# Loading the value weights from half way through the last wide projection

**Profile.** The page is one execution under the profiler, slowest core; times in us unless marked ns, Lnnn a source line. Parts: engine busy times, 40 slices in busy tenths (PEclk is TensorE's granted clock), DMA queues, the critical chain, the costliest instruction groups (busy, mean ns, idle before and its releaser), DMA issues.

```text
span 377.0 us, 6215 instructions; the slowest of 8 cores (372.3 to 377.0 us)
## 1 busy us (share of the span) xinstructions
PE 362.9 (96%) x2402; PEld 313.4 (83%) x2402; DVE 242.2 (64%) x422; ACT 211.3 (56%) x343; POOL 89.0 (24%) x73
## 2 busy tenths in 40 slices
PE   4999999998999999999999999999999999999993
PEld 4767877767678899899899798899898888889982
DVE  3992398799994999623163112333579888888584
ACT  4891667789899639603014020424358676666554
POOL 2159000002110000590008676692420000000000
PEclk9699999999999999999999999999999999999998
DMA  7992550515135613850199999907999999999401
GB/s 213 285 315 80 187 206 0 169 56 173 51 106 174 223 57 112 265 186 6 52 285 313 332 343 340 339 7 254 289 320 321 314 321 339 328 337 319 150 0 56
DMA packets 22476, 77.50 MB, mean 206 GB/s; under 512 B 2672, under 2 KB 3504, under 8 KB 22320
## 3 DMA queue, kind: packets, MB, share of 16 engines
q1 hardware_dynamic: 21296, 73.70, 59.4%
q10 hardware_dynamic: 1152, 3.41, 2.9%
HBM read 76.58 MB, written 0.52 MB: 205 GB/s over the span
## 4 chain that ended last, share of the span: by engine, by line
PE 70%; DVE 10%; DMA 6%; ACT 6%; POOL 5%; issue 2%; SPq 0%; DVEq 0%; POOLq 0%; ACTq 0%
PE ps L594 21%; PE ps L1060 8%; PE ps L680 6%; PE ps L1097 6%; PE ps L810 6%; DMA raw_h<-wstream 4%; PE ps L604 4%; PE ps L584 4%; PE ps L959 4%; POOL w_lo L519 3%; DVE w_lo L1425 2%; DVE lru_xc L1525 2%; DMA raw_own<-wstream 2%; PE ps L641 1%; POOL w_hi L514 1%
## 5 line engine op out<-in xcount | busy, mean ns | idle before, releaser
L514 POOL TENSOR_SCALAR w_hi<-raw_own 128x1024 fp32r<-128x1024 f32 x12 | 13.9, 1162 | 112.4 <-DVE lru_ix L1548 54.2
L1425 DVE TENSOR_TENSOR w_lo<-raw_own,w_hi 128x1024 fp32r<-128x1024 f32 x27 | 32.4, 1216 | 0.7 <-ACT w_hi L1139 0.7
L1139 ACT ACTIVATE w_hi<-raw_own 128x1024 fp32r<-128x1024 f32 x23 | 23.9, 1054 | 3.4 <-PE ps L1060 2.1
L594 PEld LDWEIGHTS ps<-ht,raw_early 128*128 128x128 f32 x208 | 24.6, 190 | 0.6
L594 PE MATMUL ps<-ht,raw_early 128*128 128x130 f32 x208 | 24.9, 274 | 0.0
L604 PE MATMUL ps<-a_hi,w_hi 128*128 128x512 f32 x64 | 21.0, 409 | 0.0
L594 PEld LDWEIGHTS ps<-h_own,raw_own 128*128 128x128 f32 x160 | 18.5, 190 | 2.8 <-issue 2.8
L604 PE MATMUL ps<-a_lo,w_hi 128*128 128x512 f32 x64 | 19.9, 391 | 0.0
L604 PE MATMUL ps<-a_hi,w_lo 128*128 128x512 f32 x64 | 19.8, 390 | 0.0
L1060 PE MATMUL ps<-w_hi,ht_hi 128*128 128x512 f32 (+1 forms) x48 | 19.5, 407 | 0.0
L594 PE MATMUL ps<-h_own,raw_own 128*128 128x130 f32 x160 | 19.3, 277 | 0.0
(11 more groups left out here) (294 smaller groups left out, 1018.7 us busy)
## 6 DMA issues: line engine op xcount, KB each, us to landing
raw_own<-wstream SPq DMA_DIRECT2D x52, 512.0 KB, 7.4
raw_early<-wstream SPq DMA_DIRECT2D x28, 512.0 KB, 9.2
raw_h<-wstream SPq DMA_DIRECT2D x26, 512.0 KB, 8.9
raw_gla<-wstream SPq DMA_DIRECT2D x14, 512.0 KB, 9.6
x<-xT SPq DMA_DIRECT2D x7, 512.0 KB, 11.0
raw_own<-xtok SPq DMA_DIRECT2D x7, 512.0 KB, 4.8
raw_h<-wstream ACTq DMA_DIRECT2D x4, 512.0 KB, 7.4
mem_raw<-memT SPq DMA_DIRECT2D x1, 1024.0 KB, 6.0
```

The lines of the kernel that those rows point to most:

```text
L514: pool.tensor_scalar(w_hi[:, i % SPLIT, :], raw(n)[:, :], 1.0, 1.0, ALU.mult, ALU.mult).then_inc(s_hi["pool"], 1)
L594: mm = pe.matmul(out, w[:, k * P:(k + 1) * P], rhs(k), start=(i == 0), stop=(i == KT - 1))
L1139: act.activation(w_hi[:, i % SPLIT, :], raw(n)[:, :], ACT.Identity).then_inc(s_hi["act"], 1)
L1425: dve.tensor_tensor(w_lo[:, i % SPLIT, :], raw(n)[:, :], w_hi[:, i % SPLIT, :].bitcast(F32), ALU.subtract).then_inc(s_lo["dve"], 1)
```

**Timings so far.**

- median of 3 runs: 377.79 us (377.71 to 379.33)
- the profiled execution: 378.82 us
- span of its slowest core: 377.0 us (cores: 372.3 to 377.0)
- TensorE matmuls busy: 362.9 us (96%)
- VectorE busy: 242.2 us (64%)
- ScalarE busy: 211.3 us (56%)
- moved by DMA: 77.50 MB, mean 206 GB/s

**Reference program.**

```python
h = _rmsnorm(x, g_mix[l])                       # 1024 tokens x 1024 channels
u = h @ w_in[l]
q, k, v, og, gk_lr, xr, xg = jnp.split(u, offsets, axis=-1)
glog = jax.nn.log_sigmoid((gk_lr @ w_gk[l]) + b_gk[l]) / GLA_GATE_NORMALIZER
o = _gla(qh, kh, vh, gh)                        # state over chunks, keys of all tokens before
hr = _rglru(xc, w_rg_a[l], b_rg_a[l], w_rg_x[l], b_rg_x[l], lru_lambda[l])
# in _rglru: a = exp(log_a), mult = sqrt(-expm1(2 * log_a)), then a scan over the tokens
...
hm = _rmsnorm(mem, g_mem[l])
xk, xv = jnp.split(hm @ w_xkv[l], 2, axis=-1)   # keys and values of the memory tokens
```

**Change tried.**

`project_window` takes an order of the channel blocks. The second key projection, the last of the wide ones, takes blocks 4 to 7 first, and raises a new semaphore, `s_upper`, when it has read them. The two pieces of other work inside it stay at the first and the fourth block that it takes. ScalarE issues the four loads of value weights behind the exponential of the decay logits and ahead of the last roots, after a wait for `s_upper`; it issued them after the logarithm and a table load, with a wait for the end of all wide projections.

```diff
-            def project_window(out, n, inside):
-                for k in range(KT):
+            def project_window(out, n, inside, order=range(KT)):
+                for i, k in enumerate(order):
                     for work in inside.get(k, ()):
                         work()
...
                             mm = pe.matmul(out[:, b, :], w[:, SPLIT_AT[n] % SPLIT, ws], h[:, k, b * HALF:(b + 1) * HALF],
-                                           start=(k == 0 and m == 0), stop=(k == KT - 1 and m == 2))
+                                           start=(i == 0 and m == 0), stop=(i == KT - 1 and m == 2))
+                    if k == order[0] + 3 and order[0]:
+                        mm.then_inc(s_upper, 1)
...
-            big(("k", 1), {0: (lambda: gates(3, 1),), 3: (mem_squares,)})
+            big(("k", 1), {4: (lambda: gates(3, 1),), 7: (mem_squares,)}, (4, 5, 6, 7, 0, 1, 2, 3))
...
             step(act.activation(gk_a[:, :, :], gk_a[:, :, :], ACT.Exp, scale=-1.0))
+            act.wait_ge(s_upper, 1)
+            for n in (SLOT["v", h] for h in range(GLA_HEADS)):
+                act.dma_start(raw(n)[:, :], wstream[W_ROW[n], :, :]).then_inc(s_raw[RAW_OF[n][0]], 16)
+
             step.settle()
             lru_roots(3)
...
             lru_own(2)
             load_table(ACT.Exp)
-
-            act.wait_ge(s_big, len(BIG))
-            for n in (SLOT["v", h] for h in range(GLA_HEADS)):
-                act.dma_start(raw(n)[:, :], wstream[W_ROW[n], :, :]).then_inc(s_raw[RAW_OF[n][0]], 16)
```

More of the change, by code:

```diff
@@ L375, in build @@
         s_big, s_evac, s_zevac = sem("big_full"), sem("big_evacuated"), sem("logits_evacuated")
+        s_upper = sem("upper_h_read")
         s_small, s_sevac = sem("small_full"), sem("small_evacuated")
@@ L614, in main_free, with big @@
                     pe.wait_ge(s_evac, EVACUATED[before])
-            def big(key, inside):
+            def big(key, inside, order=range(KT)):
                 u, n = BIG_AT[key], SLOT[key]
@@ L620, in big @@
                     main_free(u)
-                project_window(main[u % 2], n, inside).then_inc(s_big, 1)
+                project_window(main[u % 2], n, inside, order).then_inc(s_big, 1)
             def own(key):
```

**Outcome.** About level: a run takes 0.31% less time than it did.

| | before | after |
|---|---|---|
| median of 22 runs each | 378.64 us | 377.61 us |
| ratio, 95% interval | | 0.9969 (0.9958 to 0.9980) |
| span of the slowest core | 377.0 us (core 4) | 375.9 us (core 2) |

The kernel takes 0.31% less, which is 1.2 us of 378.64, with an interval of 0.8 to 1.6 us. In some comparisons a part of the runs was slower, at a lower granted clock on one die or both; the ratios leave those runs out.

A forecast was written before the change was run, and what follows sets the result against it. TensorE was taken as the limit where the change acts. Stops of 0.7 and perhaps 0.2 us would go, with ScalarE's price just absorbed: 0.9 us less of 377.8, so 376.9 us, range 375.6 to 378.3.

The forecast's parts named there:

- The stop: TensorE's wait ahead of the value projections, whose first weights are still loading: 0.7 us, claimed to go.
- perhaps 0.2: Smaller stops inside the 64 matmuls of the value projections, claimed to go as well: perhaps 0.2 us.
- with a tenth of a us to spare: At the third key tile, banks free at about 134.1 us, TensorE needing them at 134.2: the gain passes.
- the price: On ScalarE, four issues beside the exponential start the last roots up to 0.7 us later, delaying VectorE's emptying of banks.
- Its first term: On ScalarE, four issues take 2.62 us beside a 1.92 us exponential, so the last roots start up to 0.7 us later.
- the other side of the meeting: TensorE, after the value projections, needs the banks for the third key tile at 134.2 us, about 135.1 before.
- The side on which it could have failed: Issues slowed by token loads bring the banks 2.5 us late; TensorE stops at the third key tile, giving 378.6 us.
- Later waits follow TensorE: Behind the third key tile, waits shift with TensorE, so the sum stays 0.9 us less.

**Why the prediction was right.**

**Main cause.** The kernel became 0.31% faster (ratio 0.9969, 0.9958 to 0.9980, 1.2 us of 378.6) because TensorE no longer stops for the value weights. On the slowest core of before, the stop was 0.90 us ahead of the value projections and 0.36 us inside them (20.07 us against 19.17, on cores without a stop, from a common mark to their start; 7.44 against 7.08 us from there to the next tile). With the new order of the blocks and the loads issued in the old place the kernel took 1.0002 of the time (0.9982 to 1.0021), and the stops were back: so it is the earlier issue, and the reordering gives nothing of its own but leave for that issue. The prediction named this cause.

**The size: 0.9 us less was forecast, 1.2 (0.8 to 1.6) was measured.** The forecast of 376.9 us was reckoned from 377.8 us; beside the kernel after, at 377.6, the kernel before took 378.6, so the differences are what to compare. The total was met; two of its terms were not, and it is luck that they cancelled.
- The stop was put at 0.7 us and "perhaps 0.2" inside the 64 matmuls, 0.9 in all. It was 0.90 and 0.36, 1.26 in all. The 0.7 us that was read off is the wait of the matmuls alone; the same view listed two waits of the weight loads for these tiles, 1.1 us together. What is lost inside hides in a group's length: 7.69 us against 7.33 on cores without a stop.
- The third memory-key tile, which needs the banks of the second key projection, was to find them free with a tenth of a us to spare. Instead it waited: it lost 0.31 us on the slowest core after (7.39 us against 7.08) and 0.00 to 0.13 on the others. The same work on the slowest core before and after took 36.22 and 35.26 us, a gain of 0.96 us, and 1.26 less 0.31 gives the same within a hundredth.

**Why that tile waited although the roots were earlier than feared.** The prediction sent the price from ScalarE's issues over the last roots and VectorE's chain to those banks, and that path was right. Its first term was too large: four issues took 2.26 us and not 2.62, and the roots came 0.35 us later, not 0.7 (VectorE's wait for them rose from 5.58 to 5.93 us). But the other side of the meeting was read too late. In the time of before, the prediction had the banks empty at 134.1 and the tile ready for them at 134.2. The tile's first matmul started at 134.85 before, while the last value matmul was still running, and not at that one's end, 135.09; less 1.26 us of stops it is ready at 133.6. The banks are empty at 133.75 (133.40, and 0.35 later), and the first matmul follows 0.15 us behind that, at 133.9. The difference is the wait of 0.3 us.

**The path itself has hardly any slack.** With 1.5 us more of ScalarE's work ahead of the roots, TensorE lost 1.34 us more at the third key tile, and the kernel took 1.0025 (1.0002 to 1.0047) of the time of before. With the banks emptied right behind the last recurrence scan instead, every core ran the stretch in 34.96 or 34.97 us, which is its length without any stop, and the ratio was 0.9954 (0.9930 to 0.9978). That interval overlaps the one of the change alone, so the trace shows that wait gone, and the time doesn't show a further gain.

**The side on which it could have failed was the right one.** It was put as issues that take longer beside the token loads and bring the banks late. In the kernel after they didn't take longer (1.8 to 2.3 us on its cores). The banks did come late when the same four issues stood ahead of the logarithm in the old order: 2.81 us for four issues on the slowest core, a wait of 1.4 us for the banks, and a ratio of 1.0007 (0.9988 to 1.0026), although the value projections started at once. The place at half way was worth having because the issues start beside a 1.92 us exponential that hides most of them. It isn't shown to be the only way: the issues ahead of the logarithm, in the old order, with the banks emptied early took 0.9985 (0.9961 to 1.0009), which can't be told from no gain or from the gain of the change.

**What the prediction did not see: the stop was on half of the cores.** It read one core's stop as the kernel's. On four of eight cores the first weights landed 3.2 to 3.4 us after the issue, and TensorE never waited; on the other four they took 4.9 to 5.4 us. The slowest core was among these, so the gain of that core counted. The price, too, falls on cores that had nothing to gain: the slowest core of the traced execution after was one that had not stopped before, and its stretch grew by 0.3 us, from 34.96 to 35.26.

**"Later waits follow TensorE" is borne out by the traces.** No core takes back a stop behind the stretch. From the first turning of the decayed keys to its end, a core needs 232.6 to 232.8 us, or more, whatever it lost ahead of it: 232.7 us on a core of before that had not stopped (stretch 34.97 us) and on one that had (35.65), 232.65 us with the new order alone (36.56) and 232.65 us with 1.5 us more work ahead of the roots (36.83). Other cores needed up to 1.9 us more there, some waiting for weights that GpSimd splits and some with a stretch at a lower granted clock. A test by time was inconclusive. With the issues moved 3.3 us later the kernel took 1.0065 (1.0018 to 1.0112) of the time, on a chip with a low clock, and an interval of 0.7 to 4.5 us doesn't tell a stop that passes whole (3.0 to 3.4 us) from one that passes half.

**What to carry to other kernels.**

Moving an issue of loads costs the issuing engine's time at the new place: look for work there that runs longer than the issues (a 1.92 us exponential hid all but 0.4 us of 2.26), and follow what waits behind that engine to the next place where two chains meet. Where two chains meet within a tenth of a us, give the later one slack first: emptying the banks 6.8 us earlier made the remaining wait vanish from all eight cores. To find out when two chains meet, take the start of the waiting tile's first matmul and not the end of the work ahead of it (134.85 against 135.09 us here), and read the waits of the weight loads beside those of the matmuls (1.1 against 0.7 us). Look at all cores ahead of a forecast: a stop for a load may sit on half of them, and a gain counts only if the slowest one has it.

**What the runs showed of the hardware.**

- **One core of each pair got its loads later.** In the three kernels that issue late (before, the new order alone, and one that was meant to issue a piece of work later), exactly one core of each pair of neighbours stopped ahead of the value projections, twelve of twelve, and it was each time the one that reached the second key projection later in its own span. On it the first landing took 4.9 to 5.8 us and the four issues 2.4 to 2.9 us; on its partner 3.2 to 3.6 us and 1.8 us. That the partner's own loads are in the way fits this, but was argued and not tested: all times count from a core's own start, so these rows don't say what the partner did then. The Trainium skill (HBM Reference, Specifications (TRN2)) states that the two cores of a pair share the bandwidth of one memory domain; no run here took the partner away.
- **ScalarE issues DMAs ahead of activations that stand in front of them in the program.** With the four issues put behind the rounding of a weight tile they started at 121.34 us, 3.4 us ahead of that rounding at 124.78. Behind a wait for a scan that ended late they did move, by 3.3 us. So in this kernel a wait that is met late placed such an issue, and program order behind queued work didn't. By the Trainium skill (Perfetto Trace Analysis, Sequencer Loop) a sequencer pushes engine instructions into a queue and starts control instructions itself; the trace agrees for these issues, with the 3.4 us.
- **A longer stop cost TensorE's clock too.** In the run with the issues 3.3 us later, the granted clock was 1.00 until TensorE stopped for the value weights and fell to 0.50, the level of 1.2 GHz, soon after it went on, on the five cores that stopped for 2.5 to 4.1 us. On them the next tile started 8.83 to 9.03 us behind the first value matmul, where it is 7.08 us without a stop at 2.4 GHz. On the three other cores, with stops of 1.1 to 2.4 us, the clock stayed at 1.00 there, as it did behind the stops of 0.6 to 1.1 us in the kernel before. This chip was granted 0.81 of the clock in other stretches as well, also in a kernel without such a stop; 0.50 at this place was only behind the stops. One chip and one trace show it.
